# Two sparse attention stages: the copy of each pair's output from PSUM, on ScalarE or on VectorE

### What is the reference?

```python
def nsa_mixer(h, w_in, cmp_pe, cmp_w1, cmp_w2, w_out):
    ...
        s = jnp.where(valid, s - slopes[None, :, :, None, None] * dist, NEG)
        p_cmp = jax.nn.softmax(s, axis=-1) * valid
        o_cmp = jnp.einsum('bgrqn,bngd->bqgrd', p_cmp.astype(v_cmp.dtype), v_cmp)
        ...
        p_sel = jax.nn.softmax(s, axis=(-2, -1))
        o_sel = jnp.einsum('bgrqkl,bgqkld->bqgrd', p_sel.astype(v_g.dtype), v_g)
        ...
        p_win = jax.nn.softmax(s, axis=-1)
        o_win = jnp.einsum('bgrqs,bsgd->bqgrd', p_win.astype(vwb.dtype), vwb)
        o = g[..., 0:1] * o_cmp + g[..., 1:2] * o_sel + g[..., 2:3] * o_win
        return o.reshape(B, Q_BLK, NSA_QW)
    return sweep_blocks(block, T) @ w_out
```

### What does the change do?

The sparse mixer sets the flag `out_by_vector`, which the attention stage already knows, and its `out` becomes a VectorE copy. In the loops ScalarE no longer calls `copy_out`; VectorE calls `copy_out(p - 2)` at the head of step p, ahead of logits(p+1) and weigh(p), and the last two copies after the loop.

```diff
@@ -1574,6 +1574,7 @@
     tables = 1
     turns_in_out = True
+    out_by_vector = True
     fill_scores = (6, 8)
@@ -1686,9 +1687,9 @@
-    def out(self, act, p):
+    def out(self, dve, p):
         pair, _, tok, _ = self.at(p)
-        return act.activation(self.oT[:, pair, tok], self.out_bank(p), ACT.Copy)
+        return dve.tensor_copy(self.oT[:, pair, tok], self.out_bank(p))
```

### What does the profiler show before the change?

One profiled execution on the slowest core, in us unless ns is written; L12 is line 12 of the kernel. 1 busy time (PEld: TensorE's weight loads), 2 busy tenths in 40 slices (PEclk: granted clock), 3 DMA queues, 4 the chain that ended last, 5 costly groups with the idle time before them and its releaser, 6 DMA issues. The chain is left out here.

```text
span 3405.1 us, 48039 instructions
## 1 busy us (share of the span) xinstructions
PE 2951.1 (87%) x18781; PEld 2366.2 (69%) x18781; DVE 2535.0 (74%) x4442; ACT 1331.6 (39%) x2188; POOL 390.3 (11%) x281
## 2 busy tenths in 40 slices
PE   7986876666655699989999998999998999999899
PEld 4866762222211388978888887888887888888787
DVE  3677759999997798667878766878865886567655
ACT  1042111111111344475454555454455445455643
POOL 1011014555555100000000000000000000000000
PEclk9998897887877899999999999999998999999999
DMA  8932349999999696506758433859642865552253
GB/s 349 384 149 101 126 165 411 421 421 421 413 419 421 277 371 236 206 32 280 296 236 348 179 126 156 356 198 369 242 169 87 346 253 185 185 193 107 87 186 123
DMA packets 122951, 853.91 MB, mean 251 GB/s; under 512 B 17412, under 2 KB 18436, under 8 KB 20868
## 3 DMA queue, kind: packets, MB, share of 16 engines
q1 hardware_dynamic: 85604, 582.56, 44.2%
q0 software_dynamic: 36864, 268.45, 19.1%
q10 hardware_dynamic: 288, 0.26, 0.0%
HBM read 850.11 MB, written 1.11 MB: 250 GB/s over the span
## 5 line engine op out<-in xcount | busy, mean ns | idle before, releaser
L206 DVE TENSOR_TENSOR w_lo<-w_ring,w_hi 128x2048 fp32r<-128x2048 f32 x319 | 729.2, 2288 | 359.4 <-ACT w_hi L201 359.4
L702 PE MATMUL ps<-h_pair,w_hi 128*128 128x512 f32 x2560 | 889.7, 397 | 2.6 <-PEq L1049 1.3
L201 ACT ACTIVATE w_hi<-w_ring 128x2048 fp32r<-128x2048 f32 x326 | 623.1, 1913 | 372.6 <-PE ps L290 289.1
L706 PE MATMUL ps<-h_pair,w_lo 128*128 128x256 f32 x2560 | 665.8, 281 | 0.0
L702 PEld LDWEIGHTS ps<-h_pair,w_hi 128*128 128x128 f32 x2560 | 464.3, 188 | 92.8 <-issue 4.0
L706 PEld LDWEIGHTS ps<-h_pair,w_lo 128*128 128x128 f32 x2560 | 483.1, 189 | 29.1
L3487 PE MATMUL ps<-expert_rows,expert_diag 128*128 128x512 f32 x412 | 281.8, 821 | 204.7 <-ACT expert_diag L3569 204.7
L274 DVE CUSTOM_DVE_ANT_0 a_ring<-a_ring,cond_row 128x1024 f32<-128x1024 f32 x288 | 341.2, 1236 | 62.9 <-DMA a_ring<-in_t_stream 60.8
L3487 PEld LDWEIGHTS ps<-expert_rows,expert_diag 128*128 128x128 f32 x412 | 90.7, 243 | 372.9 <-ACT expert_diag L3569 299.5
L3406 POOL DMA_INDIRECT expert_rows<-in_experts,expert_idx x206 | 284.8, 1382 | 459.1 <-DVE expert_idx L3673 224.7
L288 PE MATMUL ps<-w_hi,hid_hi 128*128 128x512 f32 x704 | 278.6, 396 | 4.7 <-DVE hid_lo L844 4.7
(11 more groups left out here) (479 smaller groups left out, 4829.3 us busy)
## 6 DMA issues: line engine op xcount, KB each, us to landing
w_ring<-in_w_stream SPq DMA_DIRECT2D x376, 1024.0 KB, 4.9
a_ring<-in_a_stream SPq DMA_DIRECT2D x108, 1024.0 KB, 7.8
a_ring<-in_t_stream SPq DMA_DIRECT2D x36, 1024.0 KB, 10.0
a_ring<-in_m_stream SPq DMA_DIRECT2D x8, 1024.0 KB, 7.0
alibi<-in_alibi SPq DMA_DIRECT2D x3, 2048.0 KB, 7.8
cond_row<-in_cond_row SPq DMA_DIRECT2D x8, 512.0 KB, 3.8
expert_rows<-in_experts,expert_idx POOLq DMA_INDIRECT x206, 12.4
gates<-mod_rows SPq DMA_DIRECT2D x3, 1024.0 KB, 5.2
```

Of the source, the lines that this page charges most:

```text
L201: act.activation(self.w_halves(n)[0], self.w_item(n), ACT.Copy).then_inc(self.hi_made, 1)
L206: pool.tensor_tensor(self.w_halves(n)[1], self.w_item(n), self.w_halves(n)[0], ALU.subtract).then_inc(self.lo_made, 1)
L702: both = lambda: pe.matmul(core.ps[:, bank, :], w_hi[:, k, cols], core.h_pair[:, :, k, :], start=k == 0, stop=k == KD - 1)
L706: pe.matmul(core.ps[:, bank, 0:T], w_lo[:, k, cols], core.h_split[0][:, k, :], start=False, stop=False)
```

### How long did it take before?

| what | value |
|---|---|
| median of the times | 3406.48 us |
| the profiled execution's own time | 3406.93 us |
| its span | 3405.1 us |
| PE / DVE / ACT busy, whole span | 2951.1 / 2535.0 / 1331.6 us |
| first sparse stage, 1462 to 1512 us: PE / DVE / ACT busy | 42.36 / 39.94 / 45.50 us of 50 |
| the same stretch: mean granted TensorE clock | 0.99 |
| second sparse stage, 3120 to 3178 us: PE / DVE / ACT busy | 48.29 / 43.30 / 50.88 us of 58 |
| output copies on ScalarE (line 1691) | 32, of 0.26 to 0.28 us |

### Faster or slower?

The edit hardly moved the run time (+0.36%).

| what | before | after |
|---|---|---|
| median of 8 runs each | 3403.87 us | 3416.73 us |
| lowest to highest | 3399.98 to 3407.11 | 3412.58 to 3421.65 |
| ratio, 95% interval | | 1.0036 [1.0027, 1.0046] |
| the profiled execution's own time | 3406.93 us | 3414.78 us |
| its span | 3405.1 us | 3412.9 us |

The kernel became slower by 12.9 us, inside the stated range. First the same stretch of the first sparse stage that the earlier trace rows shows, now in the kernel after (timeline; lines from 1577 on are one higher than before). The brackets at the end give the idle time before the instruction and what ended it.

What follows compares the result with a forecast made beforehand. A closed loop of logits, score, value and copy was to bound both sparse stages: 8.54 us for two pairs against 7.15, 1.4 more, over some 7 double pairs a stage, 20 us in both, giving 3427 us, between 3413 and 3440.

Steps and rivals of the forecast that it cites:

- a loop closes that was open: Both sparse stages: logits, score, value, copy and next logits wait on each other in turn, 1.4 us more for two pairs.
- VectorE's added work as such fits: Each stage: VectorE gains 16 copies of 0.28 us, ScalarE loses 16 of about 0.27; by busy time alone a small gain.
- the ring takes 8.54 us for two pairs: Sparse stages: logits, score, value, copy, next logits for one long and one short pair sum to 8.54 us against 7.15.
- long logits: VectorE in the loop: logits of the long pair, read from the earlier trace as 1475.03 to 1476.88, 1.85 us.
- score and value behind them: TensorE in the loop: from the end of the long logits to the end of the value behind them, 2.27 us.
- short logits: VectorE in the loop: logits of the short pair, read from the earlier trace as 1478.10 to 1479.42, 1.32 us.
- score and value behind those: TensorE in the loop: short logits' end to value's end, 2.64 us less an estimated 0.3 for a turn, 2.34 us.
- two copies with their waits: VectorE in the loop: two output copies at 0.28 us each plus an estimated wait of 0.1 each, 0.76 us.
- some 7 double pairs in a stage: Each of two sparse stages: some 7 double pairs feel the loop, so 10 us a stage and 20 us in both.
- the wider gaps on TensorE may lower its clock: TensorE in the sparse stages: wider idle gaps may lower its clock, which would add time; no size given.
- the strongest way to the other side: Value matmuls end early, VectorE never waits; two pairs lose one 0.27 us copy, 4 us overall, 3402 us; chance of faster 0.06.

### Why was the prediction right in its mechanism and too large in its sum?

**The main cause.** The kernel became slower by 12.9 us (ratio 1.0036 [1.0027, 1.0046]) because of the place of the copy in VectorE's program, not because of the engine that does it. For each pair of heads TensorE computes the scores, VectorE makes the logits of them (bias and maxima), ScalarE takes exponentials, VectorE weighs them, TensorE turns (transposes) them, ScalarE copies them to SBUF, and the value matmuls of TensorE give the output that `copy_out` moves to SBUF. VectorE takes its instructions in order. With copy_out(p-2) ahead of logits(p+1), the logits wait for the value matmuls of p-2; TensorE does those only after score(p+1), and that score waits for the logits of p. So logits, score, value, copy and the next logits form one ring without overlap: two pairs take 8.17 us where they took 7.15. With the copies on VectorE but behind the logits, the kernel took 3407.3 us beside 3407.48 for the kernel before, ratio 1.0004 [0.9994, 1.0013]: no loss that can be measured. The Trainium skill, "PSUM — Partial Sum Buffer", section "Engine vs sequencer instructions", calls the queues of ScalarE and VectorE strict FIFO; the trace agrees, as VectorE idles 1.00 us ahead of the copy at 1480.67 while logits whose scores were ready at 1479.26 stand behind it.

**Said: a loop closes that was open.** Right. It was shown twice: taking the wait away from ahead of the logits removes the loss, and adding the wait alone to the kernel before, with no copy on VectorE, took 3413.29 us beside 3407.48, a loss of 0.25% [0.14%, 0.35%]. In its trace two pairs took 7.78 us, 0.63 of the 1.02 us that they lost in the changed kernel. The remaining 0.39 is about what the two copies inside the ring hold VectorE for, 0.20 to 0.21 us each; that kernel did not have them there.

**Said: VectorE's added work as such fits.** Right. 28 extra copies on VectorE, from SBUF, that wait for nothing left the time where it was, ratio 0.9999 [0.9990, 1.0009], and two pairs at 7.15 us; the idle 0.90 us ahead of the long weighing took them up.

**Said: the ring takes 8.54 us for two pairs (one long, one short), 1.4 more than before.** Too much; it takes 8.17. Against the forecast terms the trace after has: long logits 1.85 (said 1.85), score and value behind them 2.24 (2.27), short logits 1.31 (1.32), score and value behind those 2.21 (2.34), two copies with their waits 0.56 (0.76). The last two are the ones that were mis-sized. The copy was counted with its whole record of 0.28 us, while the next instruction starts 0.20 to 0.21 us after the copy does (1476.31 to 1476.51, 1480.67 to 1480.88); the wait was estimated at 0.1 and measured 0.07 to 0.08 from the end of the value matmuls. The other term, 2.64 us before, held a TensorE turn that had delayed the long score. Taking it out was rightly put at 0.3: the score began 0.35 us after the short logits ended at 1479.42, and begins 0.05 us after them (at 1474.02) in the changed kernel. What was left out is 0.13 us more. Before, the value matmuls behind that score began 1.21 us after it, 0.05 us after ScalarE's copy for them had ended at 1480.93; now they begin 1.08 us after it, before the score's last matmuls end. Before:

```profile
1479.77 0.70 PE L1612 MATMUL ps<-ksT,qT 64*128 64x256 f32 x4
...
1480.66 0.27 ACT L1672 ACTIVATE probs_T<-ps 47x128 f32<-47x128 f32 x1
...
1480.98 0.29 PEld L1679 LDWEIGHTS ps<-probs_T,vcmp 47*128 47x128 f32 x2
```

After:

```profile
1474.07 0.70 PE L1613 MATMUL ps<-ksT,qT 64*128 64x256 f32 x4 [0.95 <-DVE maxima L1568]
...
1475.15 0.30 PEld L1680 LDWEIGHTS ps<-probs_T,vcmp 47*128 47x128 f32 x2
```

**Said: some 7 double pairs in a stage.** Near, but the stage's ends were left out. The rows give the maxima, which close the logits of a pair, from the third pair to the last of the second stage (from 3119.5 us on; first and last start), and the last read of ScalarE's exponentials (last start). Before:

```profile
L1568 DVE TENSOR_SCALAR maxima<-maxima x14: 170/171/173, 3119.7 to 3166.5; 128x6 f32<-128x6 f32 x14
L1637 ACT ACTIVATION_READ_ACCUMULATOR logits<-logits,maxima x192: 185/197/211, 1453.2 to 3169.9; 128x1 f32 x192
```

After:

```profile
L1568 DVE TENSOR_SCALAR maxima<-maxima x14: 170/172/173, 3121.5 to 3175.0; 128x6 f32<-128x6 f32 x14
L1638 ACT ACTIVATION_READ_ACCUMULATOR logits<-logits,maxima x192: 185/189/198, 1452.2 to 3177.7; 128x1 f32 x192
```

Over these 6.5 double pairs the stage lost 6.7 us (46.8 to 53.5), but 0.7 us came back behind the last maxima: from there to the last output copy it took 9.7 us before and 9.0 after. ScalarE had fallen behind before, its last exponentials being read 3.4 us after the last maxima, and 2.7 us after them in the changed kernel. So the second stage as a whole grew by 5.9 us, as much as 5.8 double pairs make. Both errors go the same way: 7 x 1.4 = 10 us a stage was forecast, 5.9 came; 20 us in all against 11.8 by the trace and 12.9 by the times.

**Said: the wider gaps on TensorE may lower its clock.** It did not happen in the profiled execution. Between 3124 and 3172 us TensorE's busy time fell from 41.06 to 35.88 us of 48, and the granted clock was 1.00, the 2.4 GHz level, in both. In the first stage, from 1460 to 1510 us, it fell from 42.62 to 38.00 us of 50, also at 1.00 in both. Before:

```profile
3124.00:3172.00 48.00, 41.06 (x429) 32.78 (x429) 39.14 (x225) 44.81 (x198) 0.00 (x0) 1.00 0.01 2
```

After:

```profile
3124.00:3172.00 48.00, 35.88 (x387) 29.06 (x386) 38.51 (x226) 39.70 (x167) 0.00 (x0) 1.00 0.01 2
```

**Said, as the strongest way to the other side: without a wait on VectorE, 4 us are gained.** With the copies on VectorE behind the logits none of them waited inside the stage, so this was tried. Two pairs then took 7.00 us against 7.15, a gain of 0.15 and not 0.27, and the time (3407.3 beside 3407.48 us) does not tell it from zero. The copy on ScalarE had a record of 0.26 us but took only 0.16 us from its start to the start of the exponentials behind it, about what the chain lost. The Trainium skill, "ScalarE: Activation LUTs", section "What ACT_TABLE_LOAD costs", has consecutive activations overlap by about 93 ns; the trace agrees with 0.26 - 0.16 = 0.10 us. In the timeline of the kernel before:

```profile
1477.33 0.26 ACT L1672 ACTIVATE probs_T<-ps 47x128 f32<-47x128 f32 x1
...
1477.48 0.26 ACT L1691 ACTIVATE oT<-ps 128x128 f32<-128x128 f32 x1
...
1477.64 0.50 ACT L1637 ACTIVATE logits<-logits,maxima 128x256 f32<-128x256 f32 x1
```

### What carries over to other kernels?

Before an instruction is moved to another engine, write down that engine's order and ask of each instruction that it will now stand ahead of: does what the newcomer waits for depend on what this engine did just before? If so, a ring closes. Add up its links: where they come to more than the steps take now, the kernel gets slower, whatever the busy shares say. Put a late-arriving drain behind the work that others wait for (here one move of two lines turned a loss of 12.9 us into none that could be measured), and count a small instruction in a chain by start to next start, not by the length of its record.

### What did the runs show of the hardware?

A wait alone, with no copy behind it, cost 0.25% [0.14%, 0.35%] of the whole kernel; 28 real copies that waited for nothing cost nothing that could be measured, -0.01% [-0.10%, 0.09%]. A 128x128 float32 copy on VectorE had a record of 0.29 us from PSUM and 0.22 us from SBUF, but the next instruction started 0.20 and 0.14 us after it did; on ScalarE from PSUM it was 0.26 and 0.16 us.
